# The first RMS norm and the first head's projection, done by thirds of the tokens

**Trace summary.** How to read it: one execution, slowest core, us unless ns; L and a number is a source line. 1 busy time by engine, 2 the same in 40 slices (tenths; PEclk the granted TensorE clock), 3 DMA queues, 4 the chain that set the end, 5 groups by cost and what they waited for, 6 DMA issues and landing times.

```text
span 2697.5 us, 49450 instructions
## 1 busy us (share of the span) xinstructions
PE 2619.7 (97%) x20215; PEld 1873.4 (69%) x20215; DVE 1248.5 (46%) x2064; ACT 1020.5 (38%) x1886; POOL 447.4 (17%) x513
## 2 busy tenths in 40 slices
PE   8999899999999999999999999999999999999997
PEld 5666666656688668886566766667657886788765
DVE  5555533335754214444754444344467441144444
ACT  4454332224444214433443332324355441234332
POOL 4000023222023002211101010110101210122121
PEclk9999999999999999999999999999999999999998
DMA  7211269771211311124435242322411122011442
GB/s 250 63 40 42 86 221 343 242 247 51 77 64 32 81 53 63 48 88 149 121 88 92 40 111 52 95 77 74 151 72 50 62 60 59 32 64 48 145 129 86
DMA packets 257660, 266.15 MB, mean 99 GB/s; under 512 B 10668, under 2 KB 217810, under 8 KB 256796
## 3 DMA queue, kind: packets, MB, share of 16 engines
q1 hardware_dynamic: 231772, 166.10, 22.0%
q0 software_dynamic: 25088, 94.79, 9.9%
q10 hardware_dynamic: 576, 2.10, 0.2%
HBM read 227.45 MB, written 35.50 MB: 97 GB/s over the span
## 4 chain that ended last, share of the span: by engine, by line
PE 90%; DVE 5%; ACT 2%; issue 2%; DMA 0%; POOL 0%; DVEq 0%; SPq 0%; ACTq 0%; POOLq 0%
PE ps L371 48%; PE ps L1116 25%; PE ps L1920 2%; PE ps L1908 1%; PE ps L1606 1%; PE ps L1959 1%; PE ps L1685 1%; PE ps L2454 1%; PE ps L2434 1%; PE ps L2468 1%; DVE arena L872 1%; DVE hT L876 1%; PE ps L2490 1%; PE ps L2477 1%; PE ps L1671 1%
## 5 line engine op out<-in xcount | busy, mean ns | idle before, releaser
L371 PE MATMUL ps<-u,w_split 128*128 128x352 f16 (+1 forms) x4752 | 750.6, 314 | 9.8 <-DVE u L736 5.9
L371 PEld LDWEIGHTS ps<-u,w_split 128*128 128x128 f16 (+1 forms) x4752 | 461.8, 98 | 258.8 <-issue 20.3
L371 PE MATMUL ps<-arena,w_split 128*128 128x352 f16 x3663 | 560.6, 313 | 3.7 <-DVE w_split L344 1.5
L371 PEld LDWEIGHTS ps<-arena,w_split 128*128 128x128 f16 x3663 | 357.6, 98 | 200.7 <-issue 9.4
L1116 PE MATMUL ps<-hT,w_split 128*128 128x264 f16 x3456 | 400.6, 276 | 3.2 <-ACT arena L1156 3.2
L1116 PEld LDWEIGHTS ps<-hT,w_split 128*128 128x128 f16 x3456 | 337.8, 98 | 54.8 <-issue 2.1
L344 DVE SCALAR_TENSOR_TENSOR w_split<-w_raw,w_split 128x1024 f16<-128x1024 f32 (+2 forms) x133 | 184.5, 1388 | 295.8 <-ACT w_split L328 295.2
L1116 PE MATMUL ps<-u,w_split 128*128 128x264 f16 x2592 | 303.4, 276 | 0.0
L1116 PEld LDWEIGHTS ps<-u,w_split 128*128 128x128 f16 x2592 | 253.6, 98 | 38.3
L328 ACT ACTIVATE w_split<-w_raw 128x1024 f16<-128x1024 f32 (+2 forms) x133 | 155.5, 1171 | 136.7 <-PE ps L371 97.8
L342 DVE SCALAR_TENSOR_TENSOR w_split<-arena,w_split 128x512 f16<-128x512 f32 x126 | 85.9, 724 | 103.9 <-ACT w_split L322 103.9
(11 more groups left out here) (398 smaller groups left out, 2979.4 us busy)
## 6 DMA issues: line engine op xcount, KB each, us to landing
w_raw<-in_w_down SPq DMA_DIRECT2D x58, 704.0 KB, 4.7
w_raw<-in_w_in SPq DMA_DIRECT2D x56, 512.0 KB, 7.8
arena<-in_w_gu SPq DMA_DIRECT2D x18, 1024.0 KB, 5.2
w_raw<-in_w_gu SPq DMA_DIRECT2D x18, 1024.0 KB, 5.1
hT<-in_cache_k SPq DMA_DIRECT2D x64, 256.0 KB, 4.3
hT<-in_cache_k POOLq DMA_DIRECT2D x64, 256.0 KB, 4.5
hT<-in_cache_v SPq DMA_DIRECT2D x64, 256.0 KB, 5.1
hT<-in_cache_v POOLq DMA_DIRECT2D x64, 256.0 KB, 5.5
```

Source lines behind the costliest of these rows:

```text
L371: ins = pe.matmul(ps[0:m, bank, 0:GW], split_of(v, wp)[:, k * w + col * P:k * w + col * P + m], x[:, xp, k0 + k, cols(g)], start=(k == 0 a ...
```

**Starting point.**

| | before |
|---|---|
| time, median of 3 runs | 2699.34 us |
| the profiled execution's own time | 2699.14 us |
| its span | 2697.5 us |
| TensorE matmul busy, share of the span | 2619.7 us, 97% |
| VectorE busy | 1248.5 us, 46% |
| ScalarE busy | 1020.5 us, 38% |
| TensorE's share of the chain that ended last | 90% |

**Computes.**

```python
def rmsnorm(x, g):
    xf = x.astype(jnp.float32)
    y = xf * lax.rsqrt(jnp.mean(xf * xf, axis=-1, keepdims=True) + EPS)
    return (y * g.astype(jnp.float32)).astype(x.dtype)
...
        u = rmsnorm(h, g[0])
...
    proj = u @ w_in
    gate_b, gate_c, xin, q, k, v = jnp.split(
        proj, [CONV_CH, 2 * CONV_CH, 3 * CONV_CH, 3 * CONV_CH + DA_WIDTH, 3 * CONV_CH + 2 * DA_WIDTH], axis=-1)
```

**Patch.** The norm and the first nine units are done by thirds of the tokens. Roots are made in three groups of three tiles, all diagonals on GpSimd; TensorE spreads them for one third at a time. VectorE scales two row blocks of a third together, ScalarE takes their high part between its squares and weight splits, and the low parts go in turn to VectorE and GpSimd. The units of head 0 go third by third (q, k, v of the first third, then of the second, then of the last). The gains of the norms are loaded before tile 4 of x and transposed on their own; SyncE waits for them before it issues the loads of the smaller parameters and of the weights. Semaphore counts follow; the hunks that only renumber them are left out here.

```diff
@@ -611,9 +611,14 @@
             return w_cols(w_in1[0], slice(c0, c0 + P))
 
         for i in range(HEADS):
+            head_visits = []
             for first, by in ((3 * CH, "act"), (4 * CH, "dve"), (5 * CH, "act")):
-                add_panel(add_visit(w_cols(w_in0[0], slice(first + i * P, first + i * P + P)), KD, ("in0",)), by,
-                          ring=(6, 7) if i or first == 5 * CH else SIX if first == 3 * CH else (3, 7, 1))
+                head_visits.append((add_visit(w_cols(w_in0[0], slice(first + i * P, first + i * P + P)), KD, ("in0",)), by))
+                if i:
+                    add_panel(head_visits[-1][0], by, ring=(6, 7))
+            for g in range(0 if i else 3):
+                for m, (v, by) in enumerate(head_visits):
+                    add_unit(v, by, g, ring=(((6, 7, 0), (1, 2, 3), (6, 7, 5))[g][m],))
         for i in range(HC):
             for first, by in ((CH, "act"), (2 * CH, "dve"), (0, "dve")):
                 add_panel(add_visit(w_cols(w_in0[0], slice(first + i * P, first + i * P + P)), KD, ("in0",)), by,
...
@@ -683,7 +688,8 @@
             chain.link(dve.tensor_scalar(z, z, -0.5, 1.5, ALU.mult, ALU.add))
             chain.link(dve.tensor_tensor(z, z, y, ALU.mult))
 
-        POOL_LO = (1, 3, 5)
+        POOL_LO = (1, 3)
+        FIRST = 12
 
         def h_made(eng, gg, k):
 
...
+                eng.wait_ge(u_lo["dve"], FIRST // 2 + 4 * gg + k // 2 + 1)
+
+        def first_made(eng, g, j):
+            eng.wait_ge(u_lo["pool" if j in POOL_LO else "dve"], 2 * g + j // 2 + 1)
+
+
+        def pe_first_norm(pe, g):
             pe.wait_ge(const_ready, 2)
-            for t, w in tiles_of(T)[t0:t1]:
-                pe.wait_ge(root_diag, t + 1)
-                ins = pe.matmul(flat(4, T)[:, t * P:t * P + w], ones[0:w, :], diag_row[0:w, t * P:t * P + w],
-                                start=True, stop=True)
+            if g == 2:
+                pe.wait_ge(t_ready, 4)
+            for t, w in tiles_of(T):
+                a, b = max(g * GW, t * P), min((g + 1) * GW, t * P + w)
+                if a < b:
+                    pe.wait_ge(root_diag, t + 1)
+                    ins = pe.matmul(ps[:, 4 + g % 2, a - g * GW:b - g * GW], ones[0:w, :], diag_row[0:w, a:b],
+                                    start=True, stop=True)
             ins.then_inc(root_done, 1)
 
         def act_first_root(act, t0, t1):
...
-        def first_lo(eng, who, k):
-            eng.wait_ge(u_hi, k + 1)
-            eng.tensor_tensor(u[:, 1, k, :], tmp[k % 4], u[:, 0, k, :], ALU.subtract).then_inc(u_lo[who], 1)
-
-        def dve_first_norm(dve, chain):
-            dve.wait_ge(root_done, 2)
-            for k in range(KD):
-                if k >= 4:
-                    u_made(dve, -1, k - 4)
-                dve.scalar_tensor_tensor(tmp[k % 4], hT[:, k, :], gains[:, GN(0, 0) + k:GN(0, 0) + k + 1], flat(4, T),
-                                         ALU.mult, ALU.mult).then_inc(t_ready, 1)
-                if k == 0:
-                    split_lo(dve, 1)
-                if k and k - 1 not in POOL_LO:
-                    first_lo(dve, "dve", k - 1)
-            first_lo(dve, "dve", KD - 1)
+        def first_tmp(g, j):
+            return pair(19 + (4 * g + j) % 4)
+
+        def act_first_hi(act, g, j):
+            act.wait_ge(t_ready, 4 * g + j + 1)
+            act.activation(u[:, 0, 2 * j:2 * j + 2, cols(g)], first_tmp(g, j), ACT.Copy).then_inc(u_hi, 1)
+
+        def first_lo(eng, who, g, j):
+            eng.wait_ge(u_hi, 4 * g + j + 1)
+            eng.tensor_tensor(u[:, 1, 2 * j:2 * j + 2, cols(g)], first_tmp(g, j), u[:, 0, 2 * j:2 * j + 2, cols(g)],
+                              ALU.subtract).then_inc(u_lo[who], 1)
+
+        def dve_first_scaled(dve, g, j):
+            if j == 0:
+                dve.wait_ge(root_done, g + 1)
+            if g:
+                first_made(dve, g - 1, j)
+            for k in (2 * j, 2 * j + 1):
+                ins = dve.scalar_tensor_tensor(first_tmp(g, j)[:, k % 2, :], hT[:, k, cols(g)],
+                                               gains[:, GN(0, 0) + k:GN(0, 0) + k + 1], ps[:, 4 + g % 2, 0:GW],
+                                               ALU.mult, ALU.mult)
+            ins.then_inc(t_ready, 1)
 
         NORMS = (((0, 1), (0, 2)), ((0, 3), (1, 0)), ((1, 1), (1, 2)), ((1, 3),))
 
...
@@ -2736,12 +2744,14 @@
             for tt in range(NTT):
                 w = P if tt < NTT - 1 else TS
                 src = x_p[0, tt * P:tt * P + w, :] if tt < NTT - 1 else x_s.rearrange("b t d -> (b t) d")
+                if tt == 4:
+                    sp.dma_start(gains_nat[0:64, :], norms.rearrange("l n (k p) -> (l n k) p", p=P)).then_inc(gain_loaded, 16)
                 if tt % 2 == 0:
                     sp.dma_start(arena[0:w, tt, 0:D], src).then_inc(x_loaded[tt], 16)
-            sp.dma_start(gains_nat[0:64, :], norms.rearrange("l n (k p) -> (l n k) p", p=P)).then_inc(gain_loaded, 16)
-            sp.dma_start(gains_nat[64:72, :], mh_g1.rearrange("a (k p) -> (a k) p", p=P)).then_inc(gain_loaded, 16)
-            sp.dma_start(gains_nat[72:73, :], subln_g0).then_inc(gain_loaded, 16)
-            sp.dma_start(gains_nat[73:85, :], conv_w0.rearrange("a w (k p) -> (a w k) p", p=P)).then_inc(gain_loaded, 16)
+            sp.wait_ge(gain_loaded, 16)
+            sp.dma_start(more_nat[0:8, :], mh_g1.rearrange("a (k p) -> (a k) p", p=P)).then_inc(gain_loaded, 16)
+            sp.dma_start(more_nat[8:9, :], subln_g0).then_inc(gain_loaded, 16)
+            sp.dma_start(more_nat[9:21, :], conv_w0.rearrange("a w (k p) -> (a w k) p", p=P)).then_inc(gain_loaded, 16)
             sp.dma_start(sc_nat, state_conv.rearrange("a b t c -> (a b t) c")).then_inc(gain_loaded, 16)
             sp.dma_start(n_rows, state_n.rearrange("a b h (k p) -> (a b h k) p", p=P)).then_inc(gain_loaded, 16)
             for v in range(2):
...
@@ -2806,11 +2816,15 @@
             for c in range(2):
                 where(pick[:, c, :].rearrange("p (a t) -> p a t", t=NS), ALU.not_equal, 1.0, -NS * c,
                       [[-2 * NS, HEADS * 4], [-1, NS]], 1)
-            first_diagonals(pool, chain, 0, AHEAD)
+            for g in range(3):
+                first_diagonals(pool, chain, 3 * g, 3 * g + 3)
+                if g:
+                    for j in POOL_LO:
+                        first_lo(pool, "pool", g - 1, j)
             pool.wait_ge(x_ev, NTT)
             pool.dma_start(spill, hT[:, :, :]).then_inc(x_moved, 16)
-            for k in POOL_LO:
-                first_lo(pool, "pool", k)
+            for j in POOL_LO:
+                first_lo(pool, "pool", 2, j)
             for r_ in range(2):
                 for h in range(HEADS):
                     m3 = smask[:, r_, 32 * h:32 * h + 32].rearrange("p (b c t) -> p b c t", b=4, c=2)
...
@@ -2927,15 +2941,29 @@
                                      accum_out=roots[0:w, 3, tt:tt + 1])
                 if tt:
                     ins.then_inc(sq_ready, 1)
-                if tt == AHEAD:
-                    act_first_root(act, 0, AHEAD)
-            act_first_root(act, AHEAD, NTT)
-            split_hi(act, 0)
-            split_hi(act, 1)
-            act_first_norm(act)
+                if tt == 3:
+                    act_first_root(act, 0, 3)
+                if tt == 4:
+                    split_hi(act, 0)
+                if tt == 5:
+                    act_first_hi(act, 0, 0)
+                    split_hi(act, 1)
+                    act_first_root(act, 3, 6)
+                if tt > 5:
+                    act_first_hi(act, 0, tt - 5)
+            act_first_root(act, 6, NTT)
+            proj = act_proj0(act, 0, 2)
+            steps(proj, 1)
+            for j in range(4):
+                act_first_hi(act, 1, j)
+                if j == 1:
+                    steps(proj, 1)
+            steps(proj, 4)
+            for j in range(4):
+                act_first_hi(act, 2, j)
             act.wait_ge(lam_ready, 2)
             act.activation(lam_e, lam_e, ACT.Exp).then_inc(misc_ev, 1)
-            for _ in act_proj0(act, 0, 2):
+            for _ in proj:
                 pass
             for h in range(HEADS):
                 woven(act_head(act, h), act_proj0(act, 3 * h + 3, 3 * h + 5), HEAD_FILL)
...
@@ -2957,24 +2985,53 @@
             chain.link(dve.memset(roots[:, :, :], 1.0))
             chain.link(dve.memset(eps_col[:, :], D * EPS))
             dve.sem_inc(lam_ready, 1)
-            for tt in range(NTT):
+
+            def x_copy(tt):
                 w = P if tt < NTT - 1 else TS
                 dve.wait_ge(x_t, tt + 1)
                 dve.tensor_copy(hT[:, :, tt * P:tt * P + w], flat(2 * (tt % 2), 1024).rearrange(
                     "p (k t) -> p k t", t=P)[:, :, 0:w]).then_inc(x_ev, 1)
-            first_diagonals(dve, chain, AHEAD, NTT)
+            for tt in range(6):
+                x_copy(tt)
             dve.wait_ge(misc_t, 1)
-            t = ps[:, 7, :]
```

(137 more changed lines are left out.)

**Predicted.** TensorE was taken as the bound: head 0's projection ends at 59.3 us, 3.6 us early; after 1.5 us for half clock and 0.6 us for the jam, some 1.5 us remain, giving 2697.8 us (range 2691.5 to 2703.5 us).

**Outcome.** The edit hardly moved the run time (+0.24%).

| | before | after |
|---|---|---|
| time, median of 6 runs each | 2699.04 us | 2706.46 us |
| range of the runs | 2696.89 to 2700.47 us | 2703.01 to 2709.85 us |
| the profiled execution's own time | 2699.14 us | 2705.22 us |
| its span | 2697.5 us | 2703.6 us |
| TensorE matmul busy | 2619.7 us | 2620.7 us |

The ratio of after to before is 1.0024, with a 95% interval of 1.0014 to 1.0034: the kernel became slower by about 7 us. The two profiled spans differ by 6.1 us.

The account below looks back on a forecast made before the run.

Parts of the forecast that it names:

- the 1.5 us forecast: Whole kernel: what remains of head 0's projection ending 3.6 us early after half clock and jam, 0.06%.
- The first third of the tokens done near 29 us: Head 0's projection: q and k units (48 matmuls) start near 19 us, paced by ScalarE's and GpSimd's queues, done near 29 us.
- Half clock in the thinly fed start: Start of head 0's projection: the sparse start should cost 1.5 us of half clock.
- A gap of about 3 us ahead of the last third: Head 0's projection: TensorE waits for scaling, high and low part, 2.4 us and about 3 with handovers.
- Six tenths of a microsecond for the jam of weight splits and copies at the end of the projection: End of head 0's projection: next head's first panel can be split only there; splits and evacuations jam, 0.6 us.
- The other side that it named: Head 0: first third at half clock (3.6 us per row-block pair), late splits stall; 2705 us; slower by over 0.2%: 0.14.
- the unlikely case: Whole kernel: slower by over 0.2%, chance 0.14, against 0.62 for within 0.2% and 0.24 for faster.

**Why the prediction was wrong.**

The prediction was 2697.8 us, and 2706.46 us were measured. The main cause lies ahead of head 0's attention: done by thirds of the tokens, head 0's projection (216 matmuls) starts earlier and ends later. The first score matmul behind it starts at 68.65 us instead of 62.87 us, so the start lost 5.8 us instead of gaining the 1.5 us forecast, and these 5.8 us are nearly all of the 6.1 us by which the two profiled spans differ. TensorE begins the projection 7.4 us earlier, but then it waits 5.0 us inside it, needs 3.3 us more for the same matmuls because more of them run at half clock (granted clock 0.50), does 3.5 us of other work that now lies inside it, and waits 1.6 us ahead of the scores. Runs show the two large parts. With three moves against the waits (the last third's roots spread early, the weights loaded first, the last products copied out of PSUM first) the scores started at 64.39 us; with the copy of `hT` to device memory issued early and filler matmuls on top, which kept the clock at full, they started at 60.32 us.

**The first third of the tokens done near 29 us: 34.6 us. This step failed.** Half clock accounts for about 1.9 us of the 5.6 (the second pair of row blocks took 3.70 us instead of 1.79); the other 3.7 us are the time in which the other engines made the row blocks ready. The forecast named ScalarE's queue, the weight loads that go out later, and GpSimd's queue, and the wait for the second pair runs through all three. The first weight panel landed near 16.9 us, ScalarE stood 3.68 us for it with the squares of x behind it, and GpSimd's low part was done near 26.5 us. So the queues were right and their price was not. The forecast had no term for VectorE, which was busy without a break from 22.5 to 27.5 us with copies of x, splits and scalings; the low part of the last pair started only at 29.08 us and took 1.52 us. With the two panels' loads issued ahead of the wait for the gains, the panel and the second pair both came 0.7 us earlier, and the time was 2706.35 us. So the order of issue alone mends little; what a panel that is there in time would bring, no run shows.

**Half clock in the thinly fed start, taken at 1.5 us: too small, and one stretch of it had no term.** No measured line stood behind the 1.5 us, and by the price that the forecast itself gave for half clock (3.6 us for a pair of row blocks that takes 1.8 us at full) it is less than one pair loses. Two pairs ran at half. TensorE had nothing to do from 17.4 to 20.7 us, the granted clock was 0.50 from about 20 to 30 us, and twelve matmuls took 3.70 us. In all, the 216 matmuls took 38.19 us, where at twelve in 1.79 us they need 32.2 us: 6.0 us, against 2.7 us before the change. Of these, 4.2 us lie in the first third, where about 2 us of them delayed nothing because TensorE then waited for the second pair anyway, and 1.6 us in the last third, so some 3.7 us stood on the path. The cost is shown by a run: with the waits closed and the copy of `hT` issued early, half clock lasted until about 35 us, and filler matmuls in the idle spots kept the granted clock at 1.00 and moved the scores from 64.42 to 60.32 us. The time went from 2701.38 to 2697.43 us, with intervals that overlap. The Trainium skill says (TensorE: Matmul & The Clock Gate, section on the HAM clock gate) that activity releases a throttle that is the default state, and that the clock has two levels, 1.2 and 2.4 GHz; the trace agrees, with 0.50 and 1.00 as the only steady values.

**A gap of about 3 us ahead of the last third: right, 3.01 us.** The forecast missed that the matmuls behind the gap start at half clock: 72 of them took 12.38 us instead of 10.7. With the last third's roots spread early the gap and this half clock went, and the scores came 2.5 us earlier.

**Six tenths of a microsecond for the jam of weight splits and copies at the end of the projection: 1.60 us.** Copying out of PSUM first removed it, but 1.03 us came back as a wait for ScalarE a few matmuls later, and the time was 2705.78 us.

**A limit behind the projection, which had no term.** It cost nothing in the changed kernel, but a better start alone would not have reached the end. With the gap and the jam mended and the weights issued first, the scores started 4.3 us earlier than after the change, and the kernel still took 2706.97 us. The change also moved the copy of `hT` to device memory behind GpSimd's new low parts (issued at 43.6 instead of 20.0 us). The cache pages wait for that copy, and the load of the next head's third weight panel stood behind and among them: it held ScalarE for 9.7 us and TensorE for 5.0 us, and the next matmuls ran at half clock. In the kernel as changed this wait was hidden (ScalarE waited 2.0 us, TensorE did not). With the copy issued right after the diagonals, on top of the three moves, the time was 2701.38 us, 1.4 us above the kernel before (ratio 1.0004, 0.9995 to 1.0013). The forecast saw that the third panel's slot would come free late, but not the pages.

**The other side that it named.** Half clock in the first third together with late weight splits was priced at 2705 us, close to the time measured. The mechanism came true only in part, so the closeness is partly luck: two of the four pairs of row blocks ran at half clock and not all, the late splits cost 1.0 us more than forecast, and the waits for the row blocks were not in that price. Counting it as the unlikely case failed too, as in the kernel before TensorE already began the projection at half clock behind an idle stretch of 5.9 us.

What stays open: no run shows thirds clearly faster than the kernel before; the best, with fillers, has a ratio of 0.9995 (0.9986 to 1.0004). Fillers in the kernel before, which also loses 2.7 us to half clock in this projection, were not run.

**What to carry to other kernels.**

Work that is started early but fed thinly can run at half clock, and an earlier first matmul is then worth little: here 7.4 us of earlier start gave back 3.3 us to the clock and 5.0 us to waits. An instruction that waits for a load holds all that stands behind it in its engine's queue: here a weight split put among the squares held the roots of the next third. When a change reorders queues, follow each thing that moved (here a copy to device memory and the slots of the weights) to its next consumer, some tens of microseconds on. And when closing a wait does not move the time, look for the next wait that took it, rather than conclude that the first one cost nothing.

**What the runs showed of the hardware.**

A GpSimd instruction on a handful of elements stretched to the length of a VectorE instruction beside it. GpSimd and VectorE after the change:

```profile
21.54 1.26 POOL L688 TENSOR_SCALAR roots<-roots 128x3 f32<-128x3 f32 x1
```

```profile
21.53 1.22 DVE L344 SCALAR_TENSOR_TENSOR w_split<-w_raw,w_split 128x1024 f16<-128x1024 f32 x1
```

The same GpSimd instruction took 0.20 us in the first group of roots at 11.99 us, and 1.10 us in the third, again beside a weight split. The first of the two long ones lies in the chain of waits to the second pair of row blocks, so about 1 us of that wait is its, as an estimate from 1.26 and 0.20 us. The Trainium skill says (SBUF — State Buffer, "Who interferes with whom") that a VectorE instruction with two SBUF inputs contends with a GpSimd instruction that reads SBUF; the trace agrees, since the weight split reads two.

The half clock also differs from execution to execution: with the same code in the first third, it lasted until about 30 us in the profile of the changed kernel and until about 35 us in that with the roots spread early, where 24 matmuls at 30.8 us took 5.80 us instead of 3.75 us.
